# Routing: the product of gates and b_down as one fp32r matmul per half over 96 rows

## The edit

The gates of a tile (128 x 32) are written as three blocks side by side: rounded to fp32r, the remainder, and the rounded once more. One transpose turns the 96 columns to 96 rows. `b_down` is loaded three times, into 96 partitions, rounded as a whole on ScalarE, and its last 32 rows are replaced by the remainder on VectorE. One fp32r matmul per half then sums high x high, low x high and high x low in its contraction.

```diff
-        b_down = sb("b_down", [EXPERTS, D])
+        b_raw = sb("b_raw", [3 * EXPERTS, D])
+        b_parts = sb("b_parts", [3 * EXPERTS, D], F32R)
...
-        gateT = sb("gateT", [EXPERTS, P])
+        gate_parts = two("gate_parts", [P, 3 * EXPERTS], F32R)
+        gateT = sb("gateT", [3 * EXPERTS, P], F32R)
...
-                act.dma_start(b_down[:, :], a["b_down"][0]).then_inc(small_loaded, 16)
+                for n in range(3):
+                    act.dma_start(b_raw[n * EXPERTS:(n + 1) * EXPERTS, :], a["b_down"][0]).then_inc(small_loaded, 16)
 
                 def split_high(t, par, m):
 
+                    if isinstance(t, int) and t == 1:
+                        act.wait_ge(small_loaded, 96)
+                        nc.scalar.activation(b_parts[:, :], b_raw[:, :], ACT.Copy).then_inc(bias_high, 1)
...
-                    nc.scalar.activation(gateT[:, :], lg_ps[0:EXPERTS, P:2 * P], ACT.Copy).then_inc(gateT_ready, 1)
+                    nc.scalar.activation(gateT[:, :], lg_ps[0:3 * EXPERTS, P:2 * P], ACT.Copy).then_inc(gateT_ready, 1)
...
-                    nc.tensor.transpose(lg_ps[0:EXPERTS, P:2 * P], gate[par][:, :], k.ident[:, :]) \
+                    nc.tensor.transpose(lg_ps[0:3 * EXPERTS, P:2 * P], gate_parts[par][:, :].bitcast(F32), k.ident[:, :]) \
                       .then_inc(rank_ready, 1)
 
                 def biases(t, par, m):
                     pe.wait_ge(gateT_ready, t + 1)
+                    if isinstance(t, int) and t == 0:
+                        pe.wait_ge(bias_split, 1)
                     wait(pe, h2b_ready, t)
 
                     for half in range(2):
                         mm = nc.tensor.matmul(gb_ps[:, half * 512:(half + 1) * 512], gateT[:, :],
-                                              b_down[:, half * 512:(half + 1) * 512], start=True, stop=True)
+                                              b_parts[:, half * 512:(half + 1) * 512], start=True, stop=True)
...
                 def split_low(t, par, m):
+                    if isinstance(t, int) and t == 1:
+                        dve.wait_ge(bias_high, 1)
+                        low = slice(2 * EXPERTS, 3 * EXPERTS)
+                        nc.vector.tensor_tensor(b_parts[low, :], b_raw[low, :], b_parts[low, :].bitcast(F32),
+                                                ALU.subtract).then_inc(bias_split, 1)
...
-                    nc.vector.tensor_reduce(gate[par][:, :], weighted[:, :, :].rearrange("p j e -> p e j"),
-                                            AX_X, ALU.add).then_inc(picked, 1)
+                    choose.after(nc.vector.tensor_reduce(gate[par][:, :], weighted[:, :, :].rearrange("p j e -> p e j"),
+                                                         AX_X, ALU.add))
+                    nc.vector.tensor_copy(gate_parts[par][:, 2 * EXPERTS:], gate[par][:, :])
+                    choose.after(nc.vector.tensor_copy(gate_parts[par][:, 0:EXPERTS], gate[par][:, :]))
+                    nc.vector.tensor_tensor(gate_parts[par][:, EXPERTS:2 * EXPERTS], gate[par][:, :],
+                                            gate_parts[par][:, 0:EXPERTS].bitcast(F32), ALU.subtract).then_inc(picked, 1)
```

More of the change, by code:

```diff
@@ L1176, in route @@
         bias_ready = sem("bias_ready")
+        bias_high = sem("bias_high")
+        bias_split = sem("bias_split")
         h2b_ready = sem("h2b_ready")
@@ L1302, in router @@
                     if isinstance(t, int) and t == 0:
-                        pe.wait_ge(small_loaded, 64)
+                        pe.wait_ge(small_loaded, 96)
                     pe.wait_ge(hnT_ready, t + 1)
@@ L1339, in _ @@
                 norm, choose, put = Chain(dve, chain0), Chain(dve, chain1), Chain(dve, chain2)
-                CHOOSE, PUT = 7, 5
+                CHOOSE, PUT = 9, 5
                 dve.wait_ge(made, 3)
@@ L1361, in norm_rows @@
                     if isinstance(t, int) and t == 0:
-                        dve.wait_ge(small_loaded, 64)
+                        dve.wait_ge(small_loaded, 96)
                     dve.wait_ge(root_ready, t + 1)
```

## The computation

```python
logits = t @ router_w + router_b
top_val, top_idx = lax.top_k(logits, TOP_K)           # TOP_K = 4 of 32 experts
gates = jax.nn.softmax(top_val, axis=-1)
...
y = lax.ragged_dot(act, w_down, group_sizes) + b_down[e_sorted]
y = y * gates.reshape(-1)[order][:, None]
out = jax.ops.segment_sum(y, tok, num_segments=n_tok)
h = h + out                                            # h is (2048, 1024) here
```

## The kernel as it stood

| what | value |
|---|---|
| time, median of three | 3770.18 us (3759.38 to 3773.88) |
| time of the profiled execution | 3771.39 us |
| span of the profiled execution | 3769.8 us |
| TensorE busy, whole span | 3572.6 us (95%) |
| VectorE busy, whole span | 2416.1 us (64%) |
| ScalarE busy, whole span | 1558.5 us (41%) |
| first and last matmul start of `route` (L1279, L1329) | 934.5 us, 1215.9 us |
| the 64 matmul records of gates x `b_down` (L1329) | median 587 ns |

### One profiled run, no edit

How to read it: one execution, slowest core, us unless ns; L and a number is a source line. 1 busy time by engine, 2 the same in 40 slices (tenths; PEclk the granted TensorE clock), 3 DMA queues, 4 the chain that set the end, 5 groups by cost and what they waited for, 6 DMA issues and landing times.

```text
span 3769.8 us, 60035 instructions
## 1 busy us (share of the span) xinstructions
PE 3572.6 (95%) x20946; PEld 3047.7 (81%) x20946; DVE 2416.1 (64%) x3587; ACT 1558.5 (41%) x2128; POOL 774.9 (21%) x643
## 2 busy tenths in 40 slices
PE   7999989995998599999999999999999999999998
PEld 5777644442776599999999999999999999999998
DVE  2899987765554455555556666656656667676676
ACT  2222135554343233334444444444444545445454
POOL 0000000003122122222222222222122122232222
PEclk9999988887998699999999999999999999999999
DMA  2000000002222355555556665666676676767666
GB/s 108 23 17 23 1 23 0 0 0 62 89 90 84 125 155 161 168 167 167 167 175 181 181 194 178 200 197 205 203 226 211 217 210 220 234 212 223 203 220 200
DMA packets 385130, 539.34 MB, mean 143 GB/s; under 512 B 22210, under 2 KB 288451, under 8 KB 384996
## 3 DMA queue, kind: packets, MB, share of 16 engines
q1 hardware_dynamic: 356372, 454.56, 36.8%
q0 software_dynamic: 25712, 82.50, 9.6%
q10 hardware_dynamic: 2944, 0.88, 0.1%
HBM read 478.48 MB, written 59.38 MB: 143 GB/s over the span
## 4 chain that ended last, share of the span: by engine, by line
PE 66%; DMA 0%; issue 0%; DVE 0%; ACT 0%; ACTq 0%; SPq 0%
PE experts_gu_ps L1852 14%; PE experts_gu_ps L1853 14%; PE experts_gu_ps L1854 14%; PE experts_dn_ps L1868 7%; PE experts_dn_ps L1866 7%; PE experts_dn_ps L1867 7%; PE experts_xt_ps L1831 2%; DMA experts_raw<-in_w_gate_up 0%; DVE experts_wl L1900 0%; ACT experts_wh L1768 0%; ACTq L1656 0%; DVE experts_xl L1908 0%; ACT experts_xh L1774 0%; SPq L1669 0%; SPq L1561 0%
## 5 line engine op out<-in xcount | busy, mean ns | idle before, releaser
L1852 PE MATMUL experts_gu_ps<-experts_xh,experts_wh 128*128 128x256 f32 (+12 forms) x4096 | 1186.5, 290 | 8.1 <-issue 6.5
L1853 PE MATMUL experts_gu_ps<-experts_xl,experts_wh 128*128 128x256 f32 (+12 forms) x4096 | 1187.0, 290 | 0.1
L1854 PE MATMUL experts_gu_ps<-experts_xh,experts_wl 128*128 128x256 f32 (+12 forms) x4096 | 1186.0, 290 | 0.9 <-issue 0.9
L1900 DVE TENSOR_TENSOR experts_wl<-experts_raw,experts_wh 128x2048 fp32r<-128x2048 f32 x388 | 1012.2, 2616 | 200.0 <-ACT experts_wh L1768 200.0
L1852 PEld LDWEIGHTS experts_gu_ps<-experts_xh,experts_wh 128*128 128x128 f32 x4096 | 779.8, 190 | 11.2 <-issue 10.1
L1853 PEld LDWEIGHTS experts_gu_ps<-experts_xl,experts_wh 128*128 128x128 f32 x4096 | 780.3, 191 | 1.3 <-issue 0.3
L1854 PEld LDWEIGHTS experts_gu_ps<-experts_xh,experts_wl 128*128 128x128 f32 x4096 | 779.8, 190 | 1.1 <-issue 1.1
L1768 ACT ACTIVATE experts_wh<-experts_raw 128x2048 fp32r<-128x2048 f32 x388 | 740.3, 1908 | 17.0 <-DMA experts_raw<-in_w_gate_up 17.0
L1933 DVE TENSOR_SCALAR experts_g_act<-experts_gu_ps,bias_gu 128x256 f32<-128x256 f32 (+1 forms) x256 | 137.9, 538 | 645.4 <-PE experts_gu_ps L1854 645.4
L1866 PE MATMUL experts_dn_ps<-experts_wh,experts_ah 128*128 128x512 f32 x1232 | 491.4, 399 | 0.0
L1868 PE MATMUL experts_dn_ps<-experts_wh,experts_al 128*128 128x512 f32 x1232 | 481.8, 391 | 0.0
(11 more groups left out here) (224 smaller groups left out, 3814.6 us busy)
## 6 DMA issues: line engine op xcount, KB each, us to landing
experts_raw<-in_w_gate_up SPq DMA_DIRECT2D x520, 512.0 KB, 4.4
experts_raw<-in_w_down SPq DMA_DIRECT2D x256, 512.0 KB, 4.7
project_x_rows<-in_x SPq DMA_DIRECT2D x16, 512.0 KB, 3.4
route_x_t<-in_x SPq DMA_DIRECT2D x16, 512.0 KB, 3.8
hn_rows<-route_hn SPq DMA_DIRECT2D x16, 512.0 KB, 2.8
out<-route_h2b SPq DMA_DIRECT2D x16, 512.0 KB, 2.8
project_w_in<-in_w_in SPq DMA_DIRECT2D x8, 896.0 KB, 12.3
conv_norm_w_raw<-in_w_out SPq DMA_DIRECT2D x2, 1024.0 KB, 11.0
```

Source lines behind the costliest of these rows:

```text
L1852: nc.tensor.matmul(o, h[:, kk, at], xh[:, kk, 0:width], start=kk == 0, stop=False)
L1853: nc.tensor.matmul(o, h[:, kk, at], xl[:, kk, 0:width], start=False, stop=False)
L1854: mm = nc.tensor.matmul(o, lo[:, kk, at], xh[:, kk, 0:width], start=False, stop=kk == KD - 1)
L1900: nc.vector.tensor_tensor(wl[c % 3][:, ks, :], raw[(2 * c + part) % 3][:, :, :], wh[c % 3][:, ks, :].bitcast(F32), ALU.subtract) \
```

## Expected

The prediction took TensorE to bound routing, the only part it expected to change: 22 us saved by the product, less 8 for VectorE's operations and 1 for the start, gives 13 us saved, 3757 us, range 3746 to 3767.

## Timing with the edit

The kernel now needs 0.68% less time.

The changed kernel took 3738.86 us (median of seven, 3733.76 to 3750.80), the kernel before 3770.18 us (median of seven, 3755.41 to 3773.88). The ratio of the means is 0.9932, 95% interval 0.9910 to 0.9954: about 25.6 us less (the two medians differ by 31.3 us). A second comparison of the same two kernels gave 0.9935 (0.9910 to 0.9960), and the kernel before against itself 1.0002 (0.9983 to 1.0020); one slow run of the kernel before there, 4076 us at a granted clock of 0.83 where all others had 0.96, is left out throughout. The forecast was 3757 us, 3746 to 3767: the direction was right, the size half of what came.

A forecast was written before the change was run, and what follows sets the result against it.

The forecast's parts named there:

- TensorE sets the pace of routing: Routing, about 280 of 3770 us: TensorE is busy in all of a 50 us stretch, at full clock.
- The product saves 21 to 22 us: Gates times b_down in routing: TensorE held 0.5 to 0.6 us instead of 1.91, freeing 1.35 us per tile over 16 tiles.
- The three VectorE operations cost 0.5 us per tile, 8 us in all: Routing: two copies and a subtraction on the gates delay TensorE's ranks, adding some 0.5 us per tile, 8 us in all.
- 1 us for the start: Once at the start: two more loads, a ScalarE copy and a VectorE subtraction cost perhaps 1 us, mostly under first projections.
- The change acts in routing alone: Only routing, about 280 of 3770 us, changes; nothing in the experts stage overlaps it, so tile savings or losses reach the end.
- The sum: Whole kernel: 22 saved by the product, less 8 for VectorE's operations and 1 for the start, 13 us saved.

## Looking back

### Why the prediction was half of what came

**Main cause of the outcome.** The fp32r product in place of the fp32 one. With everything else of the change kept and only the product made fp32 again, the kernel took 1.0010 of the time before (0.9996 to 1.0024), against 0.9932 with the fp32r product; routing went from 262.45 back to 282.9 us. The gain reached the end by two ways: 17.7 us up to TensorE's first instruction in the experts stage, and 8.4 us in the experts stage itself, where five stops of TensorE gave way to one or two.

**TensorE sets the pace of routing: right.** It was busy in all of a 50 us stretch before, and the loop's period fell from 16.42 to 15.33 us per tile. Routing to its last add of the biases is 19.4 us shorter of about 280. At its end TensorE no longer sets the pace: GpSimd's last scatter doesn't wait for the product, so TensorE's first instruction of the experts stage comes 17.7 us earlier and not 19.4.

**The product saves 21 to 22 us: right, a little high.** With the product alone undone, routing was 20.4 us longer, and TensorE's first instruction of the experts stage came 19.0 us later. In the steady loop it is 1.25 us per tile, forecast 1.35: with the three VectorE operations and the low parts left out, from the start of the product to the second matmul behind it took 1.00 us, against 2.25 us before. The end of routing was not priced on its own. The granted clock is 0.50 there, and each of the last two products went from 3.78 us to 1.2 us; 3.9 us to the last add of the biases are in those two tiles, of which 1.4 us reached the last scatter.

**The three VectorE operations cost 0.5 us per tile, 8 us in all: wrong, this is the term of routing that failed.** The operations do delay the ranks by 0.53 us, as forecast. (The forecast saw TensorE already waiting for the gates; it was the weight load that waited 0.29 us there, while the matmuls ran on without idle time.) But with them left out (and the low parts with them) routing was only 3 us shorter, 259.5 us, and a tile 0.17 us; added beside an fp32 product they cost 1.0 to 1.3 us in all and 0.16 us per tile. TensorE waits 0.52 us longer ahead of the ranks (median of the tiles) and then runs from the ranks to the second matmul behind the product in 0.36 us less. The forecast took a wait on the path for a loss of its full length, and didn't ask whether TensorE had idle time on "issue" just behind it that the wait would absorb. The trace of the kernel before showed such time: in the tile read, a weight load stood idle on "issue" for 0.17 us ahead of the product and for 0.76 us ahead of the projection behind it. Why it is absorbed stays open: that TensorE's issue catches up while the engine waits fits the rows, and no run isolates it.

**1 us for the start: not seen.** VectorE's first add of the residual starts 13.1 and 13.8 us after the first projection matmul with the change, 14.1 and 12.7 us without, and the second follows after 13.54 us in both kernels.

**The change acts in routing alone: wrong, and worth 8.4 us.** From TensorE's first instruction in the experts stage to the end it took 2511.5 and 2510.7 us before and 2502.5 and 2502.8 us after (from the last add of the biases the difference is 6.65 us, as the last scatter gave 1.7 us of routing's gain back). In the trace of the kernel before these are five stops of TensorE of 0.9 to 2.2 us, 7.0 to 7.4 us together, at or just behind the places where it goes from one loop over the experts to the next, and after the last of them a stretch at the lower clock. In the changed kernel one or two are left, 1.4 to 1.8 us. The product, 12 matmuls in the program, shrank by 24 records, and so the code behind it lies elsewhere. With six small matmuls put in at the start of routing, as many records as were lost, routing stayed at 262.8 us and the stops came back at the same five places; behind routing it took 2557.7 us, 12 us above the changed kernel, in a profile of the slowest of ten executions (by the ratios the whole is 7 us above). With the same six in the kernel before, three of its five stops went away and others came. So it is where TensorE's program lies. That the stops are waits for code is argued, not shown: the queue that loads code moved 70 packets before, 69 after and 70 with the six matmuls, and its packets lie at these places: in the 10 us around the stop at 853 us it has two, in the 22 us ahead of them none. But it has two there in the changed kernel as well, where TensorE doesn't stop, so packets at a place don't make a stop by themselves. The Trainium skill, "Runtime: NRT & Kernel Launch", section "Instruction fetch mechanics", says that code is fetched ahead in sequence in blocks of 16 KiB, and that a taken branch to a place outside the two blocks at hand stops the engine until its block has come. The trace agrees on the size of a block (1.15 MB in 70 packets of 16,384 bytes) and on stops between one loop and the next; that a block's bound between a loop's end and the next loop's start makes the difference, no run here shows.

**The sum.** Forecast 22 - 8 - 1 = 13 us. Measured up to TensorE's first instruction in the experts stage: 19.0 for the product, less 1.3 for the parts, and nothing seen for the start, 17.7 us (in the other order it is 20.5 for the product less 2.8 for the parts); and 8.4 us in the experts stage: 26 us, 0.9932 of 3770 us. So of the 13 us that were missed some 5 us are in routing, where the parts were taken 5 to 7 us too dear, the start 1 us too dear and the product 1.5 to 3 us too high, and 8 us are in the stage that the forecast left out. Without the latter the time would have been 3738.86 + 8.4 = 3747.3 us, just inside the range of 3746 to 3767 us.

### What to carry to other kernels

A wait that a trace shows on the path is not yet a loss of its length: look at what the engine does in the next microseconds, and whether there is idle time on "issue" there that can shrink. A change of the number format of one small matmul also changes how many instructions TensorE's program holds, and in this kernel of long loops that moved stops at the loops' bounds far behind it, worth 8.4 us, a third of the gain. That it was a gain is luck: with six dummy matmuls the changed kernel had 9.0 us of such stops in place of 1.8. Before such a difference is given to the idea of a change, put as many dummy instructions where the engine idles anyway, and look at the same stage of two profiles of each kernel: here the part ahead of routing scattered by 10 us, routing and the rest by 0.3 to 1.4 us. Cut a stage at the instruction that the next stage starts from, not at the one that was changed.

### What the runs showed of the hardware

- One fp32r matmul per half of 512 columns costs the same with 32 rows of contraction as with 96: two stand as 0.72 us in both.
- From the start of two matmuls of 512 columns to the second projection matmul behind them it took 2.25 us with fp32 operands and 1.00 us with fp32r operands; where TensorE had waited some 0.5 us ahead of the ranks before them, 1.96 us and 0.79 us.
- A stop of TensorE of 1.95 us in a stream of full work was followed by a granted clock of 0.83 over 10 us, one of 2.24 us by 0.66; with what followed, these two cost 3.9 and 5.6 us. Stops of 0.9 to 1.9 us in the same two profiles cost little beyond their own length. The length alone doesn't decide: stops of 2.02 and 3.3 us in two other kernels left the clock at 1.00.
- About the same sum of stops can lie at other places: with the program of the kernel before moved on by 24 records, 7.4 us in five stops became 6.8 us in three, the longest 3.3 us.
